# The reciprocals of the softmax sums are taken by GpSimd as a power, in place of VectorE

## What was changed

GpSimd takes sums to the power -1 itself, at the head of its own step for a unit, and waits for that result before it scales p. VectorE's step loses the reciprocal and its two waits. A tile of one column that holds -1.0 is new. The signal for coef still goes to ScalarE's and GpSimd's waits; GpSimd is now its source.

```diff
@@ pool_attention, over_sums_times_gates
         taken(st, pool, plan.index[it])
+        if un == 0:
+            pool.wait_ge(st.prep, 1)
         if it[0] == "su" and it[1:] == (0, 0):
             pool.wait_ge(st.gs_in, 16 * NH)
+        pool.tensor_tensor(st.coef[:, un % 4, 0:nh], st.sums[:, un % 4, 0:nh],
+                           st.minus[:, 0:1].to_broadcast([P, nh]), ALU.pow).then_inc(st.coef_step, 1)
         pool.wait_ge(st.coef_step, un + 1)
         for j in range(nh):
@@ prep_dve
+    chain(dve.memset(st.minus[:, :], -1.0))
     dve.memset(st.nmax[:, :, :], 0.0).then_inc(st.prep, 1)
@@ dve_attention
-    def coefficients(it):
-
-        un, nh = plan.unit[it], plan.n_heads(it)
-        coef = st.coef[:, un % 4, 0:nh]
-        taken(st, dve, plan.index[it])
-        if un >= 4:
-            dve.wait_ge(st.p_ready, un - 3)
-        dve.reciprocal(coef, st.sums[:, un % 4, 0:nh]).then_inc(st.coef_step, 1)
-
@@ dve_attention, the loop over the steps
             step(arg)
-        if plan.unit_at(n - 1):
-            coefficients(plan.unit_at(n - 1))
         if n < len(plan.items):
@@ build
+        st.minus = own("minus", [P, 1])
```

## The program it belongs to

```python
def masked_softmax(s, mask):
    p = jax.nn.softmax(jnp.where(mask, s.astype(jnp.float32), NEG), axis=-1)
    return jnp.where(mask, p, 0.0)

s_s = jnp.einsum('bqgrd,bqgkd->bqgrk', qc, kg) * scale
p_s = masked_softmax(s_s, m_s[:, :, :, None, :])
o_s = jnp.einsum('bqgrk,bqgkd->bqgrd', p_s.astype(vg.dtype), vg)
...
s_w = jnp.einsum('bqgrd,bkgd->bqgrk', qc, wr[:, :, 0]) * scale
p_w = masked_softmax(s_w, m_w)
o_w = jnp.einsum('bqgrk,bkgd->bqgrd', p_w.astype(wr.dtype), wr[:, :, 1])
return gc[..., 0:1] * o_c + gc[..., 1:2] * o_s + gc[..., 2:3] * o_w
```

## Where the time went without the edit

| | before |
|---|---|
| time, median of 3 runs | 3222.24 us (3216.3 to 3225.84) |
| profiled execution, its own time | 3219.07 us |
| its span in the profile | 3217.0 us |
| granted TensorE clock, mean | 0.962 |
| PE busy | 3019.4 us (94%) |
| PE weight loads busy | 2863.1 us (89%) |
| DVE busy | 1361.2 us (42%) |
| ACT busy | 881.7 us (27%) |
| POOL busy | 474.3 us (15%) |

### Profiler output for the unedited kernel

How to read it: one execution, slowest core, us unless ns; L and a number is a source line. 1 busy time by engine, 2 the same in 40 slices (tenths; PEclk the granted TensorE clock), 3 DMA queues, 4 the chain that set the end, 5 groups by cost and what they waited for, 6 DMA issues and landing times.

```text
span 3217.0 us, 47164 instructions
## 1 busy us (share of the span) xinstructions
PE 3019.4 (94%) x19259; PEld 2863.1 (89%) x19259; DVE 1361.2 (42%) x1996; ACT 881.7 (27%) x1636; POOL 474.3 (15%) x428
## 2 busy tenths in 40 slices
PE   7999999999999999979788888889899999999999
PEld 6999989999999998979676677776798999999999
DVE  6233242332323341557456677762725233333232
ACT  3001131111111121332345555551613111111111
POOL 3122310000000040000243333331231000000000
PEclk9999999999999999989779899996999999999999
DMA  3111111111111113310100000003031111111112
GB/s 115 47 46 39 46 33 46 45 43 43 46 39 46 40 40 106 124 42 30 52 1 1 1 1 1 1 23 86 14 108 34 45 46 46 39 46 39 46 45 75
DMA packets 52573, 142.01 MB, mean 44 GB/s; under 512 B 8602, under 2 KB 23834, under 8 KB 50970
## 3 DMA queue, kind: packets, MB, share of 16 engines
q1 hardware_dynamic: 52442, 140.22, 13.8%
HBM read 125.53 MB, written 18.73 MB: 45 GB/s over the span
## 4 chain that ended last, share of the span: by engine, by line
PE 81%; DVE 9%; ACT 5%; issue 2%; POOL 2%; DMA 1%; ACTq 0%; SPq 0%; DVEq 0%; POOLq 0%
PE acc L114 60%; PE acc L541 7%; PE acc L1106 3%; PE aux L1166 3%; DVE nmax L1567 2%; ACT p L1288 2%; DVE pt_l L1231 1%; PE aux L1179 1%; PE acc L1071 1%; ACT pt_h L1238 1%; PE acc L1072 1%; POOL p L1356 1%; DVE hlo L175 1%; POOL sqacc L212 1%; DVE hidlo L441 1%
## 5 line engine op out<-in xcount | busy, mean ns | idle before, releaser
L114 PE MATMUL acc<-hhi,whi 128*128 128x364 f32 x2496 | 555.4, 331 | 37.9 <-DVE hlo L175 19.6
L114 PE MATMUL acc<-hlo,whi 128*128 128x364 f32 x2496 | 554.5, 330 | 0.0
L114 PE MATMUL acc<-hhi,wlo 128*128 128x364 f32 x2496 | 554.1, 331 | 0.0
L114 PEld LDWEIGHTS acc<-hhi,whi 128*128 128x128 f32 x2496 | 436.0, 189 | 43.1 <-issue 18.6
L96 ACT ACTIVATE whi<-raw 128x1024 fp32r<-128x1024 f32 x168 | 177.2, 1055 | 1006.4 <-PE acc L114 996.8
L114 PEld LDWEIGHTS acc<-hhi,wlo 128*128 128x128 f32 x2496 | 436.9, 189 | 0.0
L114 PEld LDWEIGHTS acc<-hlo,whi 128*128 128x128 f32 x2496 | 436.0, 190 | 0.0
L449 DVE TENSOR_TENSOR x<-acc,x 128x1092 f32<-128x1092 f32 x128 | 165.9, 1296 | 477.3 <-PE acc L114 477.3
L114 PE MATMUL acc<-hidhi,whi 128*128 128x364 f32 x1536 | 343.6, 332 | 6.5 <-DVE hidlo L441 6.5
L114 PE MATMUL acc<-hidlo,whi 128*128 128x364 f32 x1536 | 340.1, 330 | 0.0
L114 PE MATMUL acc<-hidhi,wlo 128*128 128x364 f32 x1536 | 338.9, 328 | 0.0
(11 more groups left out here) (205 smaller groups left out, 4124.1 us busy)
## 6 DMA issues: line engine op xcount, KB each, us to landing
raw<-in_w_units_dram SPq DMA_DIRECT2D x168, 512.0 KB, 3.6
rraw<-in_w_rows_dram SPq DMA_DIRECT2D x10, 1024.0 KB, 4.9
x<-in_xT_dram SPq DMA_DIRECT2D x8, 546.0 KB, 7.8
x_spill<-x SPq DMA_DIRECT2D x1, 4368.0 KB, 16.8
x<-x_spill SPq DMA_DIRECT2D x8, 546.0 KB, 4.7
out_yT_dram<-x SPq DMA_DIRECT2D x8, 546.0 KB
cc<-in_cmp_pool_dram SPq DMA_DIRECT2D x16, 256.0 KB, 2.8
out_s_win_dram<-in_cache_win_dram SPq DMA_DIRECT2D x1, 3968.0 KB
```

Source lines behind the costliest of these rows:

```text
L114: ins = pe.matmul(st.acc[:, 3 * m_set + n, 0:PIECE], w[:, slot, c:c + P], h[:, k, n * PIECE:(n + 1) * PIECE], start=(k == 0 and n_pass == ...
```

## A guess before measuring

The prediction took TensorE as the attention's busiest engine, losing time to hand-overs. From 3222 us it took 18 for the freed row maximum and added 10 for later scaling: 3214 us, range 3190 to 3252 us.

## Timing with the edit

About level: a run takes 0.43% more time than it did.

| | before | after |
|---|---|---|
| time, median | 3223.35 us (6 runs) | 3235.56 us (6 runs) |
| range of the runs | 3216.3 to 3225.84 | 3231.2 to 3239.82 |
| ratio to before | | 1.0043 (95% interval 1.0032 to 1.0054) |
| profiled execution, own time; span | 3219.07; 3217.0 us | 3233.83; 3232.0 us |
| granted TensorE clock, mean | 0.962 | 0.960 |

The kernel became slower by 0.43%. The last three rows are worked out from the starts and ends of the instructions of all 192 units in the two traces. The attention begins at 1573.8 us in the one and at 1574.2 us in the other, so 12.0 of the 15.0 us between the spans arise inside it.

What follows compares the result with a forecast made beforehand.

Steps and rivals of the forecast that it cites:

- the prediction's own two steps: In the attention: what is removed (VectorE's reciprocal and its waits), about 18 us gained; what is added (GpSimd's power), 10 us given back.
- a ring of hand-overs: In the attention, about 745 us: TensorE, the busiest engine, loses time to hand-overs; the change shortens one ring and lengthens another.
- The power costs about 0.5 us for one column: On GpSimd: 0.35 us at no columns plus some work; scaling begins about 0.6 us after the power began, against 0.34 us before.
- 40 exposures of 0.25 us: TensorE's transposes waiting for GpSimd's scaling (55 waits, 48.6 us), with some more waits joining: later scaling gives back 10 us.
- Half of ScalarE's 88 us of waiting for the row maximum is given up: VectorE's maximum runs beside the previous unit's exponentials; half of ScalarE's 88 us goes, two fifths of that reaches the end: 18 us.
- The sum: Whole kernel: 3222 us less 18 gained plus 10 given back makes 3214 us.
- The way to the other side: On GpSimd: a 1.5 us power, 60 exposures of 1.2 us cost 72 us, time 3276 us; chance of slower by over 0.3%: 0.27.

## Review

### Why the prediction was wrong

The forecast was 3214 us, a gain of 8; the measurement is a loss of 12.2 us (ratio 1.0043, interval 1.0032 to 1.0054). The main cause is the power on GpSimd. It stands between a unit's exponentials (a unit is one tile of queries, one branch and 1, 2 or 4 heads) and the scaling that TensorE's transposes wait for, and taking it out of the changed kernel (GpSimd then multiplies by the sums themselves) brought the time from 3235.56 to 3204.7 us. Against those 30.9 us stands what VectorE gave up: with reciprocals and power both gone the kernel was only 18.7 us under the one before. 30.9 less 18.7 is the loss.

In the prediction's own two steps the loss reads as follows. The power in place of the reciprocals, with VectorE's row maximum still held behind the exponentials of the unit before, took the kernel from 3223.35 to 3237.27 us, 13.9 us slower where 10 was forecast. Freeing the row maximum then gave back 1.7 us (3235.56 us), where 18 was forecast.

Point by point:

- **TensorE is the busiest engine but loses time to a ring of hand-overs; one ring is shortened and another lengthened.** This held. In the chain of waits, row maximum and exponentials fell from 16.0% to 9.4% of the attention, and GpSimd rose from 4.0% to 10.5%.
- **The power costs about 0.5 us for one column, and scaling starts a quarter of a microsecond later than it did.** Close. The power took 0.555 us for one column. Over all units scaling starts 0.24 us later after the end of the exponentials than it did (0.97 against 0.73 us), and ends 0.24 us later (2.05 against 1.82 us). From the start of the reciprocal (before) or the power (after) to the start of the scaling, the step grew by 0.31 us, from 0.42 to 0.72 us.
- **The later scaling gives back 10 us, as 40 exposures of 0.25 us.** Somewhat too small. With VectorE's row maximum held as before (waiting for the exponentials of the unit before), the reciprocals gone and the power in, the delay from the end of a unit's exponentials to the end of its scaling is 2.03 us and the kernel took 3237.27 us, a ratio of 1.0049 to the one before: 14 to 16 us for 40 us of summed delay. The forecast started from 55 waits of TensorE for the scaling, 48.6 us; these are its weight loads alone, and its matmuls waited another 18.9 us in 20 waits.
- **Half of ScalarE's 88 us of waiting for the row maximum is given up, and two fifths of that reach the end: 18 us.** This is the step that failed. In the changed kernel, putting the hold on the row maximum back alone gave 3237.27 against 3235.56 us: the freed order is worth 1.7 us by the medians and about 3 us at a like granted clock. What it freed was small: ScalarE's wait for the maximum fell by 4.2 us when the hold alone was removed (73.2 to 69.0 us), where a fall of 44 was forecast; from the kernel before to the changed one it fell by 19 us (88.2 to 69.0). Its wait for the transposes ahead of pt_h (its copy of the transposed exponentials out of PSUM) rose meanwhile, by 10.4 us with the hold alone (224.5 to 234.9 us) and by 33 us from the kernel before (202.3 us). The next exponentials stand behind pt_h in ScalarE's order, and pt_h waits for transposes that wait for the scaling. A maximum that is ready earlier then waits itself: from its end to the start of the exponentials it is 0.28 us in a unit with the hold and 0.42 us without it.
- **The sum.** It took gain and cost as independent. In these runs they were not. Without the power, the same freeing of the row maximum was worth 10.6 us (3215.3 against 3204.7 us, ratios 0.9975 and 0.9950 with intervals that just don't meet). With the power it was worth 1.7 us. The intervals of the four ratios alone do not make the gap between 10.6 and 1.7 certain; at like granted clocks it is 10.6 against about 3 us.
- **The way to the other side, a power of 1.5 us and a time of 3276 us.** It had the mechanism, the added delay, but not the size. The kernel got slower at a power of 0.555 us already; 3285.98 us were reached with the power taken twice.

That a longer delay costs a growing share is shown: from 1.26 to 2.05 us a unit, 30.9 us of 152 us of summed delay reached the end (20%), and from 2.05 to 2.93 us, 50.4 us of 167 us (30%), each time with no reciprocal and the row maximum free. Why the freed order is worth less beside the power is read from ScalarE's two waits and was not tried by changing ScalarE's order.

Two things stay open. With the maximum held, taking away the reciprocals gained 9.9 us beside the power (3247.19 to 3237.27 us) and about 8 us without it (3223.35 to 3215.3 us). In both pairs the delay to the scaling shrinks and VectorE loses 192 instructions of 0.165 us, and no run parts the two. And the granted clock was lower for a little longer: the level of 1.2 GHz held for 161 us inside the attention before, 168 us after, 144 us with neither reciprocal nor power, and 222 us with the power twice. It is no more than a part of the loss. Of the runs with a mean granted clock of 0.959 to 0.961, the 13 of the kernel before took 3220.0 to 3226.4 us and the three of the changed kernel 3231.2 to 3235.9 us, 9 us apart in their means. Whether the last 3 us of the loss come from the clock, or the clock was lower because TensorE waited more, was not isolated.

The changed kernel waits for its own power before it scales. The Trainium skill, "GPSIMD Engine Reference", section 2.1 (Instruction dispatch), says that consecutive instructions of this engine are no barrier between its cores, and asks for a wait on the producer's semaphore where the second reads partitions that another core wrote. Here power and scaling work on the same partitions, and no run left the wait out, so whether it is needed is not shown. The traces show what it spans: 0.10 us a unit from the end of the power to the start of the scaling, of the 0.72 us from start to start.

### What to carry to other kernels

Before you move a small operation to an idle engine, ask what stands between its input and the engine that ends the stage: idle time says that there is room, not that the latency is free. GpSimd idled 328 us here, and its 0.62 us for the power in each unit still cost 31 us. A wait that you take away is worth only what the next wait in the same engine's order leaves of it; look for the row that will grow (here ScalarE's pt_h) before you count the one that shrinks. Test a change that does two things by its four corners: here the freed order was worth 10.6 us without the power and 1.7 us with it.

### What the runs showed of the hardware

A power on GpSimd over 128 partitions took 555 ns for one column, 721 for two and 1020 for four: about 155 ns for each further column, where this engine's multiplication of two 128x512 tensors took 1049 ns, 2 ns a column (1275 ns with the mask as its second operand). VectorE's reciprocal of the same one to four columns took 145 to 181 ns. The Trainium skill, "GPSIMD Engine Reference", section 3.1 (Elementwise), gives 4497 ns for an addition of two tensors of 2,048 float32 columns, which is 2.2 ns a column. The multiplication here agrees with that in size. The power is some seventy-five times as long as the multiplication for each column, so no rate of an addition can be used for it. From the end of one GpSimd instruction, over its own semaphore, to the start of the next it was 0.10 us.
